# Four weight splits moved behind awaited steps, two norms scaled in halves, and the second final root taken first

## The diff under test

- Cross attention (x0 and x1), VectorE: the `lo` split behind the second query unit's copy moves behind the negated maximum of head 2 (`shifts(2)`).
- `mlp1` and `mlp2`: the scaled rows are written as two instructions of 512 columns in place of one of 1024, and TensorE waits for each half before its four transposes.
- Final norm (`mix2`): ScalarE makes both halves of `xt_hi` of row tile 0 ahead of the last two sums of squares; VectorE makes `xt_lo` of tile 0 ahead of `gained(1, 1)` and ahead of `gained_scaled(1)`; GpSimd takes the power of the second root ahead of the first.
- Mixer of the second block, VectorE: `refill(fog, 1)` moves behind the two `mixed_lo("fo", ...)`.
- `mlp2`, VectorE: `refill(u + 1, 0)` moves from between the two residual adds of tile 0 to ahead of both.

```diff
     def transposes(n, t):
-            pe.wait_ge(*normed.at((n, t)))
+            if n not in HALVED:
+                pe.wait_ge(*normed.at((n, t)))
             for j in range(2):
+                if n in HALVED:
+                    pe.wait_ge(*normed.at((n, t, j)))
                 o = claim(turn_bank(t, j), (n, t, j))
...
-        for x in FINAL_SQ[0:7]:
+        for x in FINAL_SQ[0:6]:
             final_squares(*x)
         turned_hi_part("mix2", 0, 0, xt_hi)
+        turned_hi_part("mix2", 0, 1, xt_hi)
+        final_squares(*FINAL_SQ[6])
         final_squares(*FINAL_SQ[7])
-        turned_hi_part("mix2", 0, 1, xt_hi)
...
+            for b in range(2) if n in HALVED else ():
+                blk = slice(b * NB, (b + 1) * NB)
+                if n == "mlp2":
+                    ins = dve.scalar_tensor_tensor(hn[:, t, blk], hn[:, t, blk], rstd[:, c:c + 1], shift_f_row[:, blk],
+                                                   ALU.mult, ALU.add)
+                else:
+                    ins = dve.scalar_tensor_tensor(hn[:, t, blk], src[:, t, blk], rstd[:, c:c + 1], gain[:, blk],
+                                                   ALU.mult, ALU.mult)
+                ins.then_inc(*normed.up((n, t, b)))
...
             if n == "mlp2":
                 refill(u, 0)
+                refill(u + 1, 0)
             add_residual(u, 0, 0, gate, name)
-            if n == "mlp2":
-                refill(u + 1, 0)
             add_residual(u, 1, 0, gate, name)
...
             probs(1)
-            copy1(u + 1, cq_t[:, 6:8, :], scale=1.0 / 16)
+            refill(u + 1, 0)
+            label = ("u", u + 1, 1)
+            dve.wait_ge(*fill(label))
+            dve.tensor_scalar(cq_t[:, 6:8, :], cut(bank(label), 2), 1.0 / 16, None, ALU.mult).then_inc(*free(label))
             shifts(2)
+            refill(u + 1, 1)
             out_lo(0)
...
         add_residual(u, 1, 1)
+        turned_lo_part("mix2", 0, 0, xt_lo, xt_hi)
         gained(1, 1)
-        turned_lo_part("mix2", 0, 0, xt_lo, xt_hi)
+        turned_lo_part("mix2", 0, 1, xt_lo, xt_hi)
         gained_scaled(1)
-        turned_lo_part("mix2", 0, 1, xt_lo, xt_hi)
         mix2_rows(1)
...
-        refill(UNIT["fog"], 1)
         mixed_lo("fo", 0)
         mixed_lo("fo", 1)
+        refill(UNIT["fog"], 1)
...
             gp.tensor_scalar(v2, v1, EPS, v2, ALU.mult, ALU.add).then_inc(*fin_step.up(("a", t)))
-            gp.tensor_tensor(rstd[:, 14 + t:15 + t], v1, power[:, :], ALU.pow).then_inc(*fin_r.up(("1", t)))
             gp.wait_ge(*fin_step.at(("a", t)))
             gp.wait_ge(*fin_sq.at(("g", t, 1)))
             gp.tensor_tensor(v2, v2, fin[:, 4 * t + 3:4 * t + 4], ALU.add).then_inc(*fin_step.up(("v2", t)))
             gp.wait_ge(*fin_step.at(("v2", t)))
             gp.tensor_tensor(rstd[:, 16 + t:17 + t], v2, power[:, :], ALU.pow).then_inc(*fin_r.up(("2", t)))
+            gp.tensor_tensor(rstd[:, 14 + t:15 + t], v1, power[:, :], ALU.pow).then_inc(*fin_r.up(("1", t)))
```

More of the change, by code:

```diff
@@ L322, in program @@
     rstd_done = signal("rstd_done", ROOT_ORDER)
-    normed = signal("normed", [x for x in norm_tiles if x[0] != "mix2"])
+    HALVED = ("mlp1", "mlp2")
+    normed = signal("normed", [y for x in norm_tiles if x[0] != "mix2" for y in
+                               ([x + (b,) for b in range(2)] if x[0] in HALVED else [x])])
     turned_hi = signal("transposed_hi", [(n, t, j) for n, t in norm_tiles for j in range(2)])
@@ L356, in program @@
     fin_step = signal("final_root_step", [(k, t) for t in range(T) for k in ("v1", "a", "v2")])
-    fin_r = signal("final_roots", [(k, t) for t in range(T) for k in ("1", "2")])
+    fin_r = signal("final_roots", [(k, t) for t in range(T) for k in ("2", "1")])
     h_scaled = signal("final_rows", range(T))
@@ L1584, in scaled_row @@
                 dve.wait_ge(loaded["gain_" + n], 16)
-            if n == "mlp2":
[L1586 to L1590, removed]
+            for b in range(2) if n in HALVED else ():
[7 more added lines that the diff above has]
+                ins.then_inc(*normed.up((n, t, b)))
+            if n not in HALVED:
+                dve.scalar_tensor_tensor(hn[:, t, :], src[:, t, :], rstd[:, c:c + 1], gain, ALU.mult, ALU.mult)\
+                    .then_inc(*normed.up((n, t)))
         def scaled_early(n, t):
@@ L2172, in next_gain @@
         def next_gain(last, n):
-            gp.wait_ge(*normed.at((last, T - 1)))
+            gp.wait_ge(*normed.at((last, T - 1) + ((1,) if last in HALVED else ())))
             load_gain(n)
@@ L2239, in final_roots @@
         def final_roots(t):
-            c = 8 * t
             v1, v2 = fin[:, 4 * t:4 * t + 1], fin[:, 4 * t + 2:4 * t + 3]
```

## The computation

```python
for l in range(DEPTH):                                   # 2
    hn = rms_norm(h, norm_mix_g[l])
    h = h + mixer(hn)                                    # l=0: attention + pooling, l=1: gated convolution
    h = h + cross_attention(rms_norm(h, norm_xattn_g[l]), mem_n, wq, wkv, wo)
    h = h + sq_relu_mlp(rms_norm(h, norm_mlp_g[l]), mlp_w1[l], mlp_w2[l])
x = rms_norm(h, final_norm_g)
# second block (one layer, modulated by c)
h = _rms(x) * (1.0 + scale_m) + shift_m
proj = h @ w_in                                          # forgetting attention and retention
x = x + gate_m * (mixed @ w_out)
h = _rms(x) * (1.0 + scale_f) + shift_f
x = x + gate_f * (square(relu(h @ w_mlp_in)) @ w_mlp_out)
```

## The kernel as it stood

| | |
|---|---|
| median of 3 runs | 1117.59 us (1115.75 to 1118.85) |
| the profiled execution, its time | 1117.57 us |
| the profiled execution, its span | 1115.7 us |
| TensorE matmuls (PE) busy | 1092.0 us, 98% of the span |
| VectorE (DVE) busy | 701.3 us, 63% |
| ScalarE (ACT) busy | 517.7 us, 46% |
| GpSimd (POOL) busy | 65.0 us, 6% |
| the chain that ended last | PE 92%, DVE 5%, ACT 1%, issue 1%, POOL 1% |

### One profiled run, no edit

One profiled execution on the slowest core, in us unless ns is written; L12 is line 12 of the kernel. 1 busy time (PEld: TensorE's weight loads), 2 busy tenths in 40 slices (PEclk: granted clock), 3 DMA queues, 4 the chain that ended last, 5 costly groups with the idle time before them and its releaser, 6 DMA issues.

```text
span 1115.7 us, 15646 instructions
## 1 busy us (share of the span) xinstructions
PE 1092.0 (98%) x6758; PEld 978.5 (88%) x6758; DVE 701.3 (63%) x666; ACT 517.7 (46%) x584; POOL 65.0 (6%) x116
## 2 busy tenths in 40 slices
PE   6999999999999999999999999999999998999998
PEld 4989899898989989998988898997888877898997
DVE  4656565487577667666546757667767477555543
ACT  5555554354444445334445453444564464453441
POOL 2200000000000000000001000001201010000000
PEclk9999999999999999999999999999999999999999
DMA  9835454446775765554545767576335373655531
GB/s 360 323 142 170 159 200 157 165 171 246 262 289 190 294 245 208 183 189 153 213 140 210 271 258 286 198 279 236 120 135 173 140 245 114 226 189 189 189 114 38
DMA packets 32356, 225.05 MB, mean 202 GB/s; under 512 B 3748, under 2 KB 4064, under 8 KB 7584
## 3 DMA queue, kind: packets, MB, share of 16 engines
q1 hardware_dynamic: 26640, 188.03, 46.8%
q0 software_dynamic: 5120, 34.85, 8.8%
q10 hardware_dynamic: 528, 1.16, 0.3%
HBM read 222.95 MB, written 1.08 MB: 201 GB/s over the span
## 4 chain that ended last, share of the span: by engine, by line
PE 92%; DVE 5%; ACT 1%; issue 1%; POOL 1%; DMA 0%; DVEq 0%; ACTq 0%; POOLq 0%
PE ps L485 46%; PE ps L470 38%; DVE lo L1540 1%; PE ps L545 1%; PE ps L723 1%; PE ps L744 1%; ACT hi L1062 1%; PE ps L898 0%; DMA h<-in_x 0%; PE ps L944 0%; DVE lo L1536 0%; DVE h L1577 0%; PE ps L877 0%; PE ps L668 0%; DVE work L1931 0%
## 5 line engine op out<-in xcount | busy, mean ns | idle before, releaser
L1540 DVE TENSOR_TENSOR lo<-raw,hi 128x2048 fp32r<-128x2048 f32 x171 | 390.9, 2289 | 180.4 <-ACT hi L1062 180.2
L1062 ACT ACTIVATE hi<-raw 128x2048 fp32r<-128x2048 f32 x171 | 326.8, 1913 | 299.4 <-PE ps L485 160.1
L470 PE MATMUL ps<-xt_hi,hi 128*128 128x256 f32 x1088 | 308.8, 284 | 0.0
L470 PE MATMUL ps<-xt_hi,lo 128*128 128x256 f32 x1088 | 307.9, 283 | 0.0
L470 PE MATMUL ps<-xt_lo,hi 128*128 128x256 f32 x1088 | 307.9, 283 | 0.0
L485 PE MATMUL ps<-hi,yt_hi 128*128 128x512 f32 x544 | 213.1, 392 | 2.8 <-DVE yt_lo L1829 1.4
L485 PE MATMUL ps<-lo,yt_hi 128*128 128x512 f32 x544 | 211.8, 389 | 0.0
L485 PE MATMUL ps<-hi,yt_lo 128*128 128x512 f32 x544 | 211.8, 389 | 0.0
L470 PEld LDWEIGHTS ps<-xt_hi,lo 128*128 128x128 f32 x1088 | 208.8, 192 | 0.8 <-issue 0.2
L470 PEld LDWEIGHTS ps<-xt_hi,hi 128*128 128x128 f32 x1088 | 208.8, 192 | 0.8 <-issue 0.2
L470 PEld LDWEIGHTS ps<-xt_lo,hi 128*128 128x128 f32 x1088 | 208.8, 192 | 0.0
(11 more groups left out here) (261 smaller groups left out, 1048.7 us busy)
## 6 DMA issues: line engine op xcount, KB each, us to landing
raw<-in_weights SPq DMA_DIRECT2D x176, 1024.0 KB, 5.0
work<-in_w_ada POOLq DMA_DIRECT2D x16, 1536.0 KB, 7.3
work<-in_gains POOLq DMA_DIRECT2D x6, 512.0 KB, 4.2
work<-mod_rows POOLq DMA_DIRECT2D x6, 512.0 KB, 7.3
h<-in_x SPq DMA_DIRECT2D x2, 512.0 KB, 6.2
work<-in_gains ACTq DMA_DIRECT2D x2, 512.0 KB, 7.1
work<-in_mem POOLq DMA_DIRECT2D x2, 512.0 KB, 9.2
work<-in_pool SPq DMA_DIRECT2D x1, 1024.0 KB, 16.1
```

Of the source, the lines that this page charges most:

```text
L470: mm = pe.matmul(o, ws[:, slot, k, j * P:(j + 1) * P], xs[:, c, :], start=(c == 0 and n == 0 and j % 2 == 0), stop=(c == KC - 1 and n == 2 ...
L1062: act.activation(hi[:, p % RING], raw[:, p % RING], ACT.Copy).then_inc(hi_ready, 1)
L1540: dve.tensor_tensor(lo[:, p % RING], raw[:, p % RING], hi[:, p % RING].bitcast(F32), ALU.subtract)\
```

## Measured

Run time stayed within half a per cent, down by 0.37%.

| | before | after |
|---|---|---|
| median | 1117.51 us (8 runs, 1115.75 to 1118.85) | 1113.09 us (8 runs, 1112.9 to 1113.16) |
| ratio, 95% interval | | 0.9963 (0.9955 to 0.9972) |
| span of the profiled execution | 1115.7 us | 1111.4 us |
| mean granted clock of TensorE in it | 0.998 | 1.000 |

The kernel became 0.37% faster. The executions also draw together: they covered 3.1 us before and cover 0.26 us after.

A forecast was written before the change was run, and what follows sets the result against it. TensorE, with matmuls busy 98% of the span, was taken to bound the kernel, so only its short waits could be won back. 1.4 + 1.0 + 2.1 + 0.7 - 0.2 = 5.0 us gave 1112.6 us, between 1110.6 and 1115.2.

The forecast's parts named there:

- The splits in the cross attentions and behind the forget gate: Both cross attentions and behind the forget gate: TensorE's waits for the low half go, 1.4 us and 1.0 us.
- The final norm: Final norm: earlier second root removes idle 0.51 us; first projection gains 1.3 of 1.95 us, second tile 0.3; about 2.1 us.
- The first tile's share: Final norm, first tile: idle 0.51 us ahead of the transposes goes, and 1.3 of 1.95 us at the first projection.
- The last feed-forward's split: Ahead of the last feed-forward: earlier split and row halves together keep 0.7 us of TensorE's 1.8 us wait.
- a danger: Split ahead of both residual adds holds the first by 1.5 us, gaps only move: 1118.8 us; no separate chance given.
- The halves: Both feed-forward norms: about 0.1 us VectorE cost per row tile, nothing gained at the middle one: minus 0.2 us.

## Afterwards

### Why the prediction was right in its time and wrong at the final norm

**The main cause.** Two things made the kernel faster, and only one of them was forecast. About 3.1 us are waits of TensorE removed: the kernel before takes about 1116.2 us in the executions in which TensorE's clock stays at full speed, and the changed kernel 1113.09 us. Another 1.3 us are clock: the profile of the kernel before shows TensorE's clock fall to its lower level at the final norm, 21 of 35 executions of that kernel beside the experiments had a mean granted clock of 0.998 or 0.996 and took 1117.1 us or more, and its median is 1117.51 us. The changed kernel lets TensorE idle there for 0.80 us in place of 1.95 us, and its executions stay at 0.999 or 1.000. Which of the three parts of the change at the final norm does this was not tried one by one.

**The splits in the cross attentions and behind the forget gate: forecast 1.4 + 1.0 = 2.4 us, measured 2.6 us.** The prediction counted TensorE's waits for the low half of the outputs there as gone. With these moves alone undone the kernel took 1115.68 us against 1113.09 us. The mechanism was the one named: the split of 2.3 us held up the maximum of head 2, and with it the exponential and the first outputs. The waits read 0.72 us in each attention and 0.95 us behind the gate, while TensorE was ahead by 0.84, 0.82 and 1.20 us more at the next mark. One reason is how a matmul is drawn: those of 512 columns start every 0.23 us at full clock, but each is shown 0.39 to 0.40 us long. The idle time shown behind the last one is therefore some 0.17 us shorter than the time lost.

**The final norm: forecast 2.1 us of waits, measured none at full clock.** This is the step that failed. The prediction removed the idle 0.51 us ahead of the first tile's transposes, 1.3 us of the 1.95 us behind them, and 0.3 us at the second tile. The first tile's share came in part: the wait ahead of the transposes fell from 0.51 to 0.26 us, and the first projection starts 1.15 us earlier behind them. But twelve matmuls later TensorE needs the second tile's rows, and against its own lead they came no earlier: their scaling starts at 783.32 us before and at 782.03 us after, that is 1.29 us sooner, while the changed kernel had been about 1.4 us ahead before it reached the final norm. So the 1.15 us turned into a wait of 1.10 us. With the three parts alone put into the kernel before it took 1116.23 us, where the kernel before takes 1115.83 to 1116.32 us with its clock full. With the old order and seven matmuls that compute nothing in the gap the changed kernel took 1112.89 us, 1.4 us less than with the old order and the gap empty (1114.31 us), and 0.2 us less than with the new order. What the three parts brought is the clock, 1.3 us, and the prediction did not speak of it. Two stretches of the kernel before show it:

```profile
core 0: us, PE busy (x) PEld busy (x) DVE busy (x) ACT busy (x) POOL busy (x), PEclk, DMA share, GB/s
777.50:781.50 4.00, 1.54 (x10) 0.86 (x9) 3.42 (x6) 2.02 (x6) 1.01 (x3) 0.96 0.00 0
781.50:784.20 2.70, 2.69 (x6) 2.13 (x7) 2.52 (x4) 2.08 (x2) 1.71 (x4) 0.50 0.00 0
```

TensorE is busy for 1.54 of 4.00 us, and then the granted clock (PEclk) is 0.50, the level of 1.2 GHz; six matmuls fill 2.69 us. The Trainium skill, "TensorE: Matmul & The Clock Gate", section "Wait — 56ns, not 53.3ns?", states a start-to-start time of 426.7 ns for 512 columns on the lower level; the trace agrees, with 0.42 to 0.43 us.

**Why the second tile's rows came no earlier.** The last residual add of the second tile starts 0.52 us behind the first transposes in the kernel before, and 0.53 us behind them after. From this add to the scaled rows it takes 4.56 us before and 4.88 us after:

```profile
778.76 0.68 DVE L1577 TENSOR_TENSOR h<-h,ps 128x512 f32<-128x512 f32 x1
779.48 0.63 ACT L1366 ACTIVATE late<-h 128x512 f32<-128x512 f32 x1 [2.07 <-DVE h L1577]
...
781.05 0.56 POOL L2247 TENSOR_TENSOR rstd<-fin,power 128x1 f32<-128x1 f32 x1
781.58 1.01 POOL L2250 TENSOR_TENSOR fin<-fin 128x1 f32<-128x1 f32 x1
```

and in the changed kernel, with the first tile's step at 774.21 us to compare:

```profile
774.21 0.27 POOL L2260 TENSOR_SCALAR fin<-fin 128x1 f32<-128x1 f32 x1
...
777.15 0.68 DVE L1583 TENSOR_TENSOR h<-h,ps 128x512 f32<-128x512 f32 x1
...
778.47 0.62 ACT L1371 ACTIVATE late<-h 128x512 f32<-128x512 f32 x1
...
779.70 1.32 POOL L2260 TENSOR_SCALAR fin<-fin 128x1 f32<-128x1 f32 x1
779.75 1.22 DVE L1980 TENSOR_TENSOR hn<-work 128x1024 f32<-128x1024 f32 x1
```

Three things make up the difference, read from the two traces. ScalarE now makes both high copies first, so its squares start 1.32 us behind the add in place of 0.72 us: 0.60 us later. The root has one power of 0.55 us less ahead of it. And a one-column step of the root in GpSimd is held beside VectorE's multiply of 1024 columns in both kernels, 1.01 us against 0.24 us for the first tile before, and 1.32 us against 0.27 us after: 0.28 us more. That is 0.60 - 0.55 + 0.28 = 0.33 us, of 0.32 us measured. The power taken first did not save its whole length at the first tile either: it took 0.89 us after and 0.55 us before, and so the wait there fell by 0.25 us and not by 0.51 us. No run changed one of these three alone.

**The last feed-forward's split, measured 0.6 us.** The prediction counted 0.7 us of TensorE's 1.8 us wait there as gone, for the earlier split and the halves of the rows together. With the split alone put back between the residual adds the kernel took 1113.71 us. The prediction also named a danger, that the split ahead of both adds would hold the first one by 1.5 us and the root with it. The first half of this happened: the first add waits until 915.29 us for a split of 2.29 us, and comes 2.37 us sooner than before while TensorE is 3.86 us ahead. But the root waits for the second add too, and that one came 4.58 us sooner (921.20 us before, 916.62 us after), a gain of 0.7 us.

**The halves: forecast a cost of 0.2 us beside their share of that gain, measured 0.5 us of cost in all.** With whole rows the kernel took 1112.57 us. The prediction let the halves keep their gain at the last feed-forward. In fact TensorE's next wait there hangs on VectorE's queue: residual add, squares, high copy, low copy. The transposes come 0.5 us sooner after the start of the rows, and the next projection comes 0.13 us later (4.81 us against 4.68 us). The trace shows nearly the same loss at the middle feed-forward and at the second tile of the last one. Three such steps make 0.4 us, which is what the trace shows between two marks.

**The sum.** 1112.6 us was forecast and 1113.09 us measured: the final norm gave 0.8 us less than forecast, and from another cause, the halves cost 0.3 us more, and the splits in the attentions and behind the gate gave 0.2 us more. Read between the first transposes of the first cross attention and the last matmul, which leaves out the difference in the start, undoing the splits costs 2.79 us, undoing the move between the adds 0.68 us, and whole rows give back 0.44 us: 3.0 us together. The kernel before with the final norm's three parts, at full clock, stands 3.10 us behind the changed kernel between the same marks. So these pieces are the whole gain at full clock.

That the time came so close is in part luck. The 1.3 us of the clock, which was not forecast, stood in for 2.1 us of waits that brought nothing. Without it the kernel would have gained 3.1 us from 1116.2 us, which is 0.28% and not the forecast "over 0.3%".

### What to carry to other kernels

Follow a gap past its end: an earlier start is worth only what the next wait of the same engine leaves of it, so name that next wait, and what it hangs on, before counting. Look at the granted clock behind every gap of the bounding engine and at the clock of each execution: where times fall into groups with the mean clock, a gap can cost more than its idle time. Filling it with matmuls that compute nothing was worth as much here as shortening it. Splitting an instruction for an earlier hand-over costs its overhead on every path that hangs on the same queue, and pays only where the hand-over itself is what ends the wait behind it.

### What the runs showed of the hardware

- An idle stretch of 1.95 us on TensorE, amid 4.00 us in which it was busy for 1.54 us, brought its clock from 1.00 to 0.50 in some executions and not in others of one and the same program. The price was about 1.4 us for one drop (1116.2 against 1117.6 us). In the profile at a mean clock of 0.997 the clock was still at 0.50 in the stretch from 784.0 to 786.0 us, and that execution took 1115.65 us, 2.8 us more than those of the same kernel without a drop. With 0.80 us of idle time in its place no drop was seen. Nor did the wait of 1.80 us ahead of the last feed-forward in the kernel before bring one: the granted clock reads 1.00 from 924 to 933 us. Why some executions drop and others do not stays open.
- At the very start the granted clock reads 1.00, but matmuls of 512 columns start every 0.43 us from 13.7 to 16.3 us, and every 0.23 us from 16.7 us on. The column of the clock does not show this; the spacing does. The 0.43 us are those of the lower level at the final norm; that the cause is the clock here too is an inference. From the kernel before:

```profile
15.83 0.63 PE L485 MATMUL ps<-hi,xt_hi 128*128 128x512 f32 x1
16.26 0.56 PE L485 MATMUL ps<-lo,xt_hi 128*128 128x512 f32 x1
...
16.89 0.39 PE L485 MATMUL ps<-hi,xt_hi 128*128 128x512 f32 x1
17.12 0.39 PE L485 MATMUL ps<-lo,xt_hi 128*128 128x512 f32 x1
```

- A GpSimd instruction on one column took 1.32 us beside VectorE's multiply of 1024 columns with two inputs on chip, and 0.27 us for the other tile without it. The Trainium skill, "SBUF — State Buffer", section "Who interferes with whom", states that a VectorE instruction with two inputs in SBUF contends with a GpSimd instruction that reads SBUF. The trace agrees: the GpSimd step ends at 781.02 us, 0.05 us behind the multiply, and in the order of before the step beside the same multiply took 1.01 us against 0.24 us. Not every overlap costs time: in the kernel before a power of 0.56 us, no longer than with VectorE idle, started at 775.92 us beside a VectorE product of 512 columns with two inputs on chip (775.94 us, 0.71 us). No run here kept the two apart.
